# The expert loop of a two-block layer: full turns, token lists on four column tiles, and a one-expert pass that holds the weights

## The edit

Four things. The loop has full turns only: the last turn has its pair pass too, so there are 3n places, and the constant in the count of turns goes from 0.5 to 2.5 to match. The token list is made by four matmuls with `ve` (32 columns) held on four column tiles, which write four partial rows into bank 7; ScalarE copies them, and one matmul with `ixsum` adds them and turns them; this last matmul stands behind the down matmuls. In the single pass gate and up hold a 128x128 block of the weights and move the 128 tokens past it, so the gated rows come out turned and need no transposes. The turned gated rows have a buffer for each kind of pass.

```diff
@@ groups
-            with eng.Fori(2, n - 1) as i:
-                for h in range(2):
-                    half(i, h)
-            half(n - 1, 0)
+            with eng.Fori(2, n) as i:
+                body(i)
@@ moe_dve, the count of turns
-            link(dve.tensor_scalar(rsm[13][:, 0:8], iof[:, 0:8], 3.0, 0.5, ALU.mult, ALU.add))
+            link(dve.tensor_scalar(rsm[13][:, 0:8], iof[:, 0:8], 3.0, 2.5, ALU.mult, ALU.add))
@@ load_moe
-            with sp.Fori(2, n - 1) as i:
+            with sp.Fori(2, n) as i:
                 body(i)
-            gate_up(n - 1, 0)
-            downs(n - 2, 1)
-            downs(n - 2, 2)
-            downs(n - 1, 0)
+            downs(n - 1, 1)
+            downs(n - 1, 2)
@@ moe_pe
-            def index(n, h):
+            def listed(n):
                 w(pe, "oh", n + 1)
+                for t in range(NT_X):
+                    mm = pe.matmul(bank[7][32 * t:32 * t + 32, 0:P], ve[:, t, :], oh[:, t, :], start=True, stop=True)
+                mm.then_inc(S("row_mm"), 1)
+
+            def index(n):
+                w(pe, "ixrow", n + 1)
                 w(pe, "kept", n)
-                v = 3 if h == 0 else 5
-                for t in range(NT_X):
-                    mm = pe.matmul(bank[0][:, 0:v], oh[:, t, :], ve[:, t, 0:v], start=(t == 0), stop=(t == NT_X - 1))
-                mm.then_inc(S("ix_mm"), 1)
+                pe.matmul(bank[0][:, 0:5], ixrow, ixsum[:, 0:5], start=True, stop=True).then_inc(S("ix_mm"), 1)
...
                 if h == 0:
                     w(pe, "wg0", 16 * (i + 1))
-                    for k in range(KD):
-                        if k == 4:
-                            w(pe, "xgT", 2 * (n + 1))
-                        mm = pe.matmul(bank[3][:, :], xgT[0][:, k, :], wv[:, k, :], start=(k == 0), stop=(k == KD - 1))
+                    for m in range(4):
+                        for k in range(KD):
+                            if m == 0 and k == 4:
+                                w(pe, "xgT", 2 * (n + 1))
+                            mm = pe.matmul(bank[3][:, m * P:(m + 1) * P], wv[:, k, m * P:(m + 1) * P], xgT[0][:, k, :],
+                                           start=(k == 0), stop=(k == KD - 1))
...
-                index(n + 2, h)
+                listed(n + 2)
                 if not (isinstance(n, int) and n == 0):
                     down(n - 1, 1 - h, i if h else i - 1)
+                index(n + 2)
                 turn(n + 1, 1 - h, i if h == 0 else i + 1)
-                w(pe, "aa", n + 1)
-                w(pe, "aT", n)
-                for m in range(2):
-                    mm = pe.transpose(bank[4][:, m * P:(m + 1) * P], aa[:, m * P:(m + 1) * P], ident)
-                mm.then_inc(S("at_mm"), 1)
+                if h == 1:
+                    w(pe, "aa", n + 1)
+                    w(pe, "aT", i)
+                    for m in range(2):
+                        mm = pe.transpose(bank[4][:, m * P:(m + 1) * P], aa[:, m * P:(m + 1) * P], ident)
+                    mm.then_inc(S("at_mm"), 1)
@@ moe_act
+            def listed(n):
+                w(act, "row_mm", n + 1)
+                w(act, "ix_mm", n)
+                act.activation(ixrow, bank[7][:, 0:P], ACT.Copy).then_inc(S("ixrow"), 1)
...
                 act.activation(ag, bank[3][:, 0:F_EXP], ACT.Silu).then_inc(S("ag"), 1)
+                listed(n + 2)
                 widen(n + 1, 1 - h)
@@ moe_dve
-                w(dve, "ix_mm", n)
+                w(dve, "row_mm", n)
...
+                    if h == 0:
+                        w(dve, "dn_mm", n - 1)
+                        dve.tensor_tensor(aT[0].rearrange("p m c -> p (m c)"), ag, bank[3][:, F_EXP:2 * F_EXP], ALU.mult).then_inc(S("aa"), 1)
+                    else:
+                        w(dve, "at_mm", i)
+                        dve.tensor_tensor(aa, ag, bank[3][:, F_EXP:2 * F_EXP], ALU.mult).then_inc(S("aa"), 1)
```

More of the change, by code:

```diff
@@ L1400, in build @@
         aa = at(MB + 3840, F_EXP)
-        aT = at(MB + 4096, F_EXP).rearrange("p (m c) -> p m c", m=2)
+        aT = [at(o_, F_EXP).rearrange("p (m c) -> p m c", m=2) for o_ in (PL + 256, MB + 4096)]
         item_i = at(MB + 4352, NCOL).bitcast(I32)
@@ L1412, in build @@
         wsl = [at(MB + 5098 + i, 1) for i in range(2)]
-        ve = at(PL + 160, 20).rearrange("p (t v) -> p t v", t=NT_X)
+        ve = at(PL + 768, NT_X * 32).rearrange("p (t v) -> p t v", t=NT_X)
+        ixrow = at(PL + 896, P)
+        ixsum = at(PL + 1024, 8)
         tokf = at(MB + 5116, 4)
@@ L1438, in w, with groups @@
             eng.wait_ge(S(name), val)
-        def groups(eng, half):
+        def groups(eng, body):
             w(eng, "plan", 1)
             n = eng.value_load(cnt_i[0:1, 0:1], min_val=0, max_val=G_MAX - G_MIN) + G_MIN
-            for i in range(2):
-                for h in range(2):
-                    half(i, h)
-            with eng.Fori(2, n - 1) as i:
-                for h in range(2):
-                    half(i, h)
-            half(n - 1, 0)
+            body(0)
+            body(1)
+            with eng.Fori(2, n) as i:
+                body(i)
             return n
@@ L1596, in down @@
             def down(n, h, i):
-                w(pe, "aT", n + 1)
+                if h == 0:
+                    w(pe, "aa", n + 1)
+                else:
+                    w(pe, "aT", i + 1)
                 w(pe, "y", n)
@@ L1606, in down @@
                         for k in range(2):
-                            mm = pe.matmul(bank[5 + half][:, :], aT[:, k, :], wv[:, k, half * 512:half * 512 + 512],
+                            mm = pe.matmul(bank[5 + half][:, :], aT[0][:, k, :], wv[:, k, half * 512:half * 512 + 512],
                                            start=(k == 0), stop=(k == 1))
@@ L1615, in down @@
                         for k in range(2):
-                            pe.matmul(bank[5 + half][0:HALF, :], aT[:, k, 0:HALF], wa[:, k, c_], start=(k == 0), stop=(k == 1))
-                            mm = pe.matmul(bank[5 + half][HALF:P, :], aT[:, k, HALF:P], wb[:, k, c_], start=(k == 0), stop=(k == 1))
+                            pe.matmul(bank[5 + half][0:HALF, :], aT[1][:, k, 0:HALF], wa[:, k, c_], start=(k == 0), stop=(k == 1))
+                            mm = pe.matmul(bank[5 + half][HALF:P, :], aT[1][:, k, HALF:P], wb[:, k, c_], start=(k == 0), stop=(k == 1))
@@ L1618, in down @@
                 mm.then_inc(S("dn_mm"), 1)
[L1620 to L1626, removed]
-                    for k in range(KD):
-                        if k == 4:
-                            w(pe, "xgT", 2 * (n + 1))
-                        mm = pe.matmul(bank[3][:, :], xgT[0][:, k, :], wv[:, k, :], start=(k == 0), stop=(k == KD - 1))
[L1631 to L1640, removed]
-                index(n + 2, h)
-                if not (isinstance(n, int) and n == 0):
-                    down(n - 1, 1 - h, i if h else i - 1)
-                turn(n + 1, 1 - h, i if h == 0 else i + 1)
-                w(pe, "aa", n + 1)
-                w(pe, "aT", n)
-                for m in range(2):
-                    mm = pe.transpose(bank[4][:, m * P:(m + 1) * P], aa[:, m * P:(m + 1) * P], ident)
-                mm.then_inc(S("at_mm"), 1)
@@ L1650, in moe_pe, with body @@
-            index(0, 0)
-            index(1, 1)
-            pe.wait_ge(S("sgl"), 1)
+            def body(i):
+                for h in range(2):
+                    n = i * 2 + h
+                    w(pe, "xgT", 2 * n + 1)
+                    w(pe, "aa", n)
+                    if h == 0:
+                        w(pe, "wg0", 16 * (i + 1))
+                        wv = slot[0][:, 0:GUW].rearrange("p (k c) -> p k c", k=KD)
+                        for m in range(4):
[4 more added lines that the diff above has]
+                                               start=(k == 0), stop=(k == KD - 1))
+                    else:
+                        w(pe, "wg1", 16 * (i + 1))
+                        w(pe, "wg2", 16 * (i + 1))
+                        wa, wb = [slot[s][:, 0:GUW].rearrange("p (k c) -> p k c", k=KD) for s in (1, 2)]
+                        for k in range(KD):
+                            if k == 4:
+                                w(pe, "xgT", 2 * (n + 1))
+                            pe.matmul(bank[3][0:HALF, :], xgT[1][:, k, 0:HALF], wa[:, k, :], start=(k == 0), stop=(k == KD - 1))
+                            mm = pe.matmul(bank[3][HALF:P, :], xgT[1][:, k, HALF:P], wb[:, k, :], start=(k == 0), stop=(k == KD - 1))
+                    mm.then_inc(S("gu_mm"), 1)
+                    listed(n + 2)
+                    if not (isinstance(n, int) and n == 0):
+                        down(n - 1, 1 - h, i if h else i - 1)
+                    index(n + 2)
+                    turn(n + 1, 1 - h, i if h == 0 else i + 1)
+                    if h == 1:
+                        w(pe, "aa", n + 1)
+                        w(pe, "aT", i)
+                        for m in range(2):
```

(64 more changed lines are left out.)

## The program it belongs to

```python
def moe_ffn(h, ...):
    scores = jax.nn.sigmoid((hf @ router_w).astype(jnp.float32))
    ...
    _, top_idx = lax.top_k(jnp.where(exp_keep, sel, -jnp.inf), TOP_K)   # TOP_K = 6, 64 experts
    top_w = jnp.take_along_axis(scores, top_idx, axis=-1)
    top_w = top_w / jnp.sum(top_w, axis=-1, keepdims=True) * ROUTED_SCALE
    ...
    def expert_block(args):
        tok, e = args
        return swiglu(h_pad[tok], w_gate[e], w_up[e], w_down[e])
    ...
    return (routed + swiglu(hf, s_gate, s_up, s_down)).reshape(bsz, n, d)
```

## The kernel as it stood

| | |
|---|---|
| time, median of 3 | 2175.9 us (2171.41 to 2178.57) |
| profiled execution, its own time | 2175.91 us |
| its span in the profile | 2173.9 us |
| PE (TensorE matmul) busy | 2072.4 us, 95% |
| PEld (weight load, overlaps PE) busy | 1241.6 us, 57% |
| DVE (VectorE) busy | 993.6 us, 46% |
| ACT (ScalarE) busy | 372.8 us, 17% |
| POOL (GpSimd) busy | 219.9 us, 10% |
| mean granted clock of TensorE | 0.99 |
| granted clock and DMA share, 720 to 800 us | 1.00, 1.00 |
| granted clock and DMA share, 1040 to 1120 us | 1.00, 0.97 |

### Profiler output for the unedited kernel

How to read it: one execution, slowest core, us unless ns; L and a number is a source line. 1 busy time by engine, 2 the same in 40 slices (tenths; PEclk the granted TensorE clock), 3 DMA queues, 4 the chain that set the end, 5 groups by cost and what they waited for, 6 DMA issues and landing times. The chain is left out here.

```text
span 2173.9 us, 30465 instructions
## 1 busy us (share of the span) xinstructions
PE 2072.4 (95%) x11858; PEld 1241.6 (57%) x11858; DVE 993.6 (46%) x2078; ACT 372.8 (17%) x789; POOL 219.9 (10%) x283
## 2 busy tenths in 40 slices
PE   6999999999899999999999989999999999999998
PEld 2455567874554444444444444554888668885443
DVE  3554347654532222222222278552755354546564
ACT  3113434441211111111111031110111110000000
POOL 7000023420001111111111100000000000000000
PEclk9999999999999999999999999999999999999999
DMA  9631010020459999999999551112222222223442
GB/s 394 247 117 39 1 41 3 3 89 1 162 227 421 412 405 400 395 398 396 390 387 383 214 229 59 59 59 78 111 83 78 78 77 78 87 107 124 185 166 105
DMA packets 47514, 396.09 MB, mean 182 GB/s; under 512 B 11129, under 2 KB 11257, under 8 KB 20272
## 3 DMA queue, kind: packets, MB, share of 16 engines
q1 hardware_dynamic: 34160, 369.17, 42.8%
q0 software_dynamic: 13248, 25.42, 3.1%
HBM read 389.60 MB, written 27.79 MB: 192 GB/s over the span
## 5 line engine op out<-in xcount | busy, mean ns | idle before, releaser
L2201 PE MATMUL bank<-arena 128*128 128x512 f32 x448 | 198.2, 601 | 2.6 <-SPq L2174 2.6
L2297 PE MATMUL bank<-arena 128*128 128x256 f32 x896 | 194.1, 380 | 0.5 <-DVE arena L2788 0.5
L2368 PE MATMUL bank<-arena 128*128 128x256 f32 x896 | 193.6, 380 | 0.1
L2408 PE MATMUL bank<-arena 128*128 128x512 f32 x448 | 192.7, 593 | 0.1
L2297 PEld LDWEIGHTS bank<-arena 128*128 128x128 f32 x896 | 170.5, 190 | 24.4 <-DVE arena L2788 0.9
L2368 PEld LDWEIGHTS bank<-arena 128*128 128x128 f32 x896 | 170.5, 190 | 23.0 <-issue 0.3
L1638 PE MATMUL bank<-arena 128*64 128x512 f32 x352 | 155.2, 594 | 22.6 <-DMA arena<-in_wexp 21.3
L1630 PE MATMUL bank<-arena 128*128 128x512 f32 x368 | 164.0, 599 | 2.6 <-ACT arena L1718 0.3
L1639 PE MATMUL bank<-arena 128*64 128x512 f32 x352 | 155.8, 596 | 0.0
L1946 DVE TENSOR_TENSOR arena<-arena,bank 128x256 f32<-128x256 f32 x45 | 19.0, 423 | 284.2 <-ACT arena L1723 284.2
L2408 PEld LDWEIGHTS bank<-arena 128*128 128x128 f32 x448 | 85.3, 190 | 107.0 <-issue 105.2
(11 more groups left out here) (576 smaller groups left out, 2909.9 us busy)
## 6 DMA issues: line engine op xcount, KB each, us to landing
arena<-in_wexp SPq DMA_DIRECT2D x67, 2048.0 KB, 15.7
arena<-in_wexp SPq DMA_DIRECT2D x67, 1024.0 KB, 15.4
arena<-in_w2f SPq DMA_DIRECT2D x24, 2048.0 KB, 7.6
arena<-in_wmod SPq DMA_DIRECT2D x12, 2048.0 KB, 9.2
arena<-in_w2j SPq DMA_DIRECT2D x8, 2048.0 KB, 7.5
arena<-in_win SPq DMA_DIRECT2D x6, 2048.0 KB, 10.5
arena<-expert_rows SPq DMA_DIRECT2D x12, 1024.0 KB, 15.5
arena<-in_w2t SPq DMA_DIRECT2D x8, 1536.0 KB, 6.7
```

What stands on the lines that cost most here:

```text
L2201: mm = pe.matmul(bk, wv[:, k, :], rhs[:, k, :], start=(k == 0), stop=(k == nk - 1))
L2297: mm = pe.matmul(bk[:, 0:HT], lhs[:, k, :], right[:, k, :], start=(first and k == 0), stop=(k == nk - 1), skip_group_check=not last or not ...
L2368: mm = pe.matmul(b[:, 0:HT], lhs(k), rhs(k), start=(first and k == 0), stop=(k == 3), skip_group_check=not last or not first)
L2408: mm = pe.matmul(b[:, :], lhs(f), rhs(f), start=(g % 8 == 0 and f == 0), stop=(g % 8 == 7 and f == 1))
```

## Expected

The prediction took weight traffic to bound the expert loop, TensorE following closely. From 2175.9 us it subtracted 12.7 us for one single pass less and 4 us for cheaper passes: 2159 us, range 2149 to 2174.

## On the chip

Run time went down by 0.5%.

The kernel after takes 2165.05 us (median of 10, 2159.7 to 2168.96) for 2175.3 us of the kernel before, run beside it on the same chip: a ratio of 0.995, 95% interval 0.9938 to 0.9961. The profiled spans are 2165.1 and 2173.9 us. The chip now runs 22 turns of 26.7 us, 44 passes for 45.

What follows compares the result with a forecast made beforehand.

Steps and rivals of the forecast that it cites:

- The first term: Expert loop's turn count: 22 full turns remain, one single pass less, 13.88 - 1.14 = 12.7 us gained.
- the second: The pass itself: DMA at 98.5% lets a turn give back at most 0.4 us; 0.2 us over 22 turns, 4 us.
- that branch: Loop's last pair: both experts exist, count stays 23, a pair pass of about 13 us is added, about 2188 us; slower 0.13.
- Their price: Single pass's gate and up: 64 short matmul records replace 16 long ones, at most 8.3 us for 7.13 us.
- The late gather: Gather behind the down matmuls: starts about 3.5 us later, with 10.9 us to landing; should just fit.

## Review

### Why the prediction was right, and where one of its terms was off

The forecast was 2159 us, a gain of 16.7 us: 12.7 us from one pass fewer and 4 us from cheaper passes. The kernel took 2165.05 us for 2175.3 us, a gain of 10.3 us (8.5 to 13.5 us by the interval), within the range of 2149 to 2174 us. The first term and its mechanism held; the second gave nothing. Without it the same sum gives 2163.2 us. The 2 us that are left lie within the interval.

**The main cause: one pass fewer.** The kernel before ran 22 full turns and one more single pass, the kernel after runs 22 full turns. Changing this alone took the kernel from 2177.02 to 2164.62 us, ratio 0.9941 (0.9925 to 0.9957), as much as the whole change (0.995, 0.9938 to 0.9961); in the two profiles the stretch from the last pair pass to the last scatter shrank from 32.66 to 20.11 us, 12.6 us.

**How many turns remain was read from the scatters' bytes, and rightly.** Whether the count falls to 22 or stays 23 isn't in the diff: it depends on the tokens. The prediction read it from the scatters of the kernel before: the last single pass moved 0.23 MB, about 56 rows, so its item wasn't large, and the last pair moved 0.02 MB, about 5 rows, most likely one small expert beside an empty place. The 1408 records of the single pass's gate and up (22 times 64) and the loads for 66 places in the profile after show 22 turns. Had both experts been there, a pair pass more instead of a single pass less would have been run; that branch was given 0.13 and wasn't tried.

**The size of the first term.** Forecast 12.7 us from the length of one single pass without its wait for weights; measured 12.4 us with this part alone, and 12.6 us in the timelines. Nothing of it is hidden, because the last pass of the kernel before stands where the weights have landed (84 GB/s between 1204.2 and 1208.9 us, for about 400 GB/s in the loop), and the reading back of the rows waits for its scatter: from the issue of the last scatter to the end both kernels take 946.2 us.

**The term that was mis-sized: the pass itself.** The prediction gave 4 us to the cheaper passes, 0.2 us in each of 22 turns, on the ground that DMA left room for 0.4 us. The wait for weights on which it stood, put at about 1.1 us a turn, was 21.3 us over the 22 turns, 1.0 us a turn. Measured gain: nothing. With the new lists and the held weights, but the old 45 passes, the kernel took 2178.39 us for 2177.02 us, ratio 1.0004 (0.9994 to 1.0014), which leaves room for a gain of 1.3 us at most. The saving is real, 0.30 us a turn, 6.8 us in all once the gate and up loads are halved (2136.39 us with the new passes, 2143.16 us with the old ones); with full loads it turns into waiting for weights, 29.2 us for 20.2 us between 630 and 1190 us. A DMA share of 98.5% was read as 1.5% of slack that a faster TensorE could use. It isn't slack: the engines' last per cent stayed unused in the kernel after as well (87.2 + 11.4 = 98.6%), with longer waits of TensorE beside it, and in the two longest of these waits the engines' share was 1.07 and 0.98. Lost clock is no rival here: in the profile of the new passes with the old turns the granted clock never fell in the loop, and that kernel gained nothing either.

**What the pass is made of.** The prediction set two transposes and a few tenths of the index in either pass against dearer gate and up matmuls. Their price, bounded at 8.3 us from a block of 144 columns, measured 7.41 us for 7.13 us; from start to start it is 7.33 us for 6.96 us. The lists gave what was expected, 0.28 us in the single pass and 0.37 us in the pair pass (start to start, with gate and up loads halved so that no weights are waited for). The transposes that went gave 0.02 us: TensorE stands 0.25 us in their place, waiting for ScalarE's copy of the token rows. So the single pass, which the held weights were to serve, is no shorter (12.84 us for 12.77 us), and all of the 0.30 us a turn comes from the lists.

**The late gather.** The prediction held that a gather issued 3.5 us later, behind the down matmuls, would just fit. It does: it is issued 12.8 us after the start of the single pass, for 9.0 us before, lands 10.4 us later, and TensorE waits for no gather in the profile after.

### What to carry to other kernels

Where nearly every turn of a loop has a wait for loads and the DMA engines are full, cheaper compute in the turn moves time into that wait; here a wait of 1 us in a turn of 26.6 us was enough to take in all of the 0.30 us. Price such a saving at zero until the bytes go down, and look for the gain at the loop's ends, where the queues are nearly empty: a whole pass less at the end was worth its whole length. Work that is taken away where its engine would then wait for another one gives little, here 0.02 us of 0.38 us: look first at what ends next at that place. When a loop's length depends on the data, bytes per gather or scatter in the trace of the kernel before tell how full the last iterations are, and so help to say what a new rule for the count will do.

### What the runs showed of the hardware

**Four times the weight loads for 5% more time.** The single pass's gate and up went from 16 records of 512 columns, each with a load of 128x128 float32 weights, to 64 records of 128 columns with 64 loads: 6.96 us became 7.33 us from start to start, although the 64 loads alone are 7.22 us of busy time on the load side (158.9 us over 22 passes, from the page of the kernel after):

```profile
L1635 PEld LDWEIGHTS bank<-arena 128*128 128x128 f32 x1408 | 158.9, 192 | 7.6 <-issue 6.9
```

The loads run beside the matmuls almost wholly, with all 128 rows in use. The Trainium skill, "TensorE: Matmul & The Clock Gate", section "Part 3: Packing small matmuls", says that "LDWEIGHTS overlaps with in-flight MATMULs only when row_grp differs"; here all loads take all 128 rows, and they overlap, so the "only" doesn't hold for them, and the measurement decides. The same section names a second way, a load into the background weight buffer; which way these loads take, no run shows.

**The rate of the loads.** Between 640 and 720 us the loop of the kernel after moves 419 GB/s, with a DMA share of 1.01, almost all of it from HBM to SBUF:

```profile
640.00:720.00 80.00, 77.10 (x488) 45.41 (x486) 19.82 (x60) 10.47 (x24) 12.12 (x12) 1.00 1.01 419
```

The Trainium skill, "DMA: Bandwidth & Descriptors", section "Where 436 GB/s comes from", gives 435 GB/s as the ceiling of the 16 ports and about 358 GB/s as the HBM side's, half of a stack's rate for each of two cores, which is said to bind in such transfers. The trace, with one core at work, is above the second figure and under the first; what two cores would get, no run shows.

**The clock after a wait.** Twice in the loop of the kernel after, the clock fell for some microseconds after TensorE had waited for weights. The first time, timeline and then busy time by stretch (PE alone, clock, DMA share, GB/s):

```profile
879.65 0.61 PE L1644 MATMUL bank<-arena 128*64 128x512 f32 x1 [2.57 <-DMA arena<-in_wexp]
...
880.99 1.06 PE L1644 MATMUL bank<-arena 128*64 128x512 f32 x1
881.84 1.06 PE L1644 MATMUL bank<-arena 128*64 128x512 f32 x1
...
884.38 0.59 PE L1644 MATMUL bank<-arena 128*64 128x512 f32 x1
```

```profile
879.60:883.00 3.40, 3.35 (x12) 0.70 0.95 401
```

From 880.99 to 884.38 us four pairs of matmuls follow one another at 0.85 us for 0.43 us, the lower of the two levels (1.2 GHz); the 0.70 above is the mean of a stretch with both levels, and from 882 to 884 us the granted clock is 0.50. 1.7 us are lost. The turn pays little of it: the next pair pass then waits for no weights. The second fall, 0.54 from 1092.3 to 1096 us, stands behind a wait of 1.59 us. In other turns waits of 2.64 and 2.63 us were followed by no fall, so no length of wait can be named from this trace.
